# Block ends by half rows: quarter-wise down projections, a fused residual, and transposes moved between fills

**Profile.** One profiled execution on the slowest core, in us unless ns is written; L12 is line 12 of the kernel. 1 busy time (PEld: TensorE's weight loads), 2 busy tenths in 40 slices (PEclk: granted clock), 3 DMA queues, 4 the chain that ended last, 5 costly groups with the idle time before them and its releaser, 6 DMA issues.

```text
span 957.9 us, 15627 instructions
## 1 busy us (share of the span) xinstructions
PE 925.8 (97%) x6624; PEld 858.1 (90%) x6624; DVE 568.7 (59%) x645; ACT 482.9 (50%) x654; POOL 55.2 (6%) x67
## 2 busy tenths in 40 slices
PE   8999999999999989999999999999999599999996
PEld 7999998878898889999988999987998499999885
DVE  6788466895755655554543854665844745554533
ACT  6566467763645554444434644666544544444332
POOL 1000003450000000000000220000000000000000
PEclk9999999999999999999999999999999799999999
DMA  8856444235642565555555796424652355555551
GB/s 264 267 189 190 144 148 138 90 91 193 207 169 88 180 204 187 175 175 178 191 202 176 238 271 207 132 100 132 222 172 91 110 167 184 175 175 178 201 192 44
DMA packets 121061, 163.80 MB, mean 171 GB/s; under 512 B 4076, under 2 KB 106916, under 8 KB 121012
## 3 DMA queue, kind: packets, MB, share of 16 engines
q1 hardware_dynamic: 117684, 151.99, 49.0%
q0 software_dynamic: 3328, 11.10, 3.8%
HBM read 162.01 MB, written 1.07 MB: 170 GB/s over the span
## 4 chain that ended last, share of the span: by engine, by line
PE 83%; DVE 10%; ACT 4%; issue 2%; DMA 1%; SPq 0%; DVEq 0%; POOL 0%; ACTq 0%; POOLq 0%
PE bank L449 75%; DVE w_lo L1148 2%; DVE ntmp L1211 1%; PE bank L756 1%; PE bank L727 1%; DVE x L1214 1%; DVE ntmp L1190 1%; ACT ntmp L867 1%; PE bank L645 1%; PE bank L551 1%; DMA d_pair<-in_ssm_d_dram 1%; DVE stats L1179 1%; DVE stats L1181 1%; PE bank L811 1%; DMA pre_row<-in_kv_norm_g_dram 1%
## 5 line engine op out<-in xcount | busy, mean ns | idle before, releaser
L1148 DVE TENSOR_TENSOR w_lo<-w_raw,w_hi 128x2048 fp32r<-128x2048 f32 x135 | 309.1, 2294 | 215.2 <-ACT w_hi L845 215.1
L449 PE MATMUL bank<-actT_hi,w_hi 128*128 128x256 f32 x1280 | 365.5, 286 | 3.6 <-DVE actT_lo L1198 1.6
L449 PE MATMUL bank<-actT_lo,w_hi 128*128 128x256 f32 x1280 | 363.8, 284 | 0.0
L449 PE MATMUL bank<-actT_hi,w_lo 128*128 128x256 f32 x1280 | 363.7, 284 | 0.0
L845 ACT ACTIVATE w_hi<-w_raw 128x2048 fp32r<-128x2048 f32 x135 | 256.7, 1907 | 94.7 <-DMA w_raw<-in_ffn_w_down_dram 52.8
L449 PEld LDWEIGHTS bank<-actT_hi,w_hi 128*128 128x128 f32 x1280 | 246.9, 193 | 5.8 <-issue 5.0
L449 PEld LDWEIGHTS bank<-actT_lo,w_hi 128*128 128x128 f32 x1280 | 246.9, 193 | 0.1
L449 PEld LDWEIGHTS bank<-actT_hi,w_lo 128*128 128x128 f32 x1280 | 246.9, 193 | 0.0
L449 PE MATMUL bank<-w_hi,hT_hi 128*128 128x512 f32 x176 | 68.6, 390 | 0.0
L449 PE MATMUL bank<-w_lo,hT_hi 128*128 128x512 f32 x176 | 68.6, 390 | 0.0
L449 PE MATMUL bank<-w_hi,hT_lo 128*128 128x512 f32 x176 | 68.5, 389 | 0.0
(11 more groups left out here) (209 smaller groups left out, 1293.1 us busy)
## 6 DMA issues: line engine op xcount, KB each, us to landing
w_raw<-in_ffn_w_gu_dram SPq DMA_DIRECT2D x44, 1024.0 KB, 5.1
w_raw<-in_ffn_w_down_dram SPq DMA_DIRECT2D x22, 1024.0 KB, 4.9
w_raw<-in_ssm_w_in_dram SPq DMA_DIRECT2D x20, 1024.0 KB, 5.4
w_raw<-in_mem_w_kv_dram SPq DMA_DIRECT2D x16, 1024.0 KB, 5.5
w_raw<-in_ssm_w_out_dram SPq DMA_DIRECT2D x8, 1024.0 KB, 5.0
w_raw<-in_mem_w_q_dram SPq DMA_DIRECT2D x8, 1024.0 KB, 5.4
w_raw<-in_mem_w_o_dram SPq DMA_DIRECT2D x8, 1024.0 KB, 5.0
w_raw<-in_w_kv_dram SPq DMA_DIRECT2D x8, 1024.0 KB, 5.6
```

Of the source, the lines that this page charges most:

```text
L449: ins = pe.matmul(dst, a, b, start=first and n == 0, stop=last and n == len(passes) - 1, skip_group_check=True)
L1148: dve.tensor_tensor(lo[:, s, :], raw[:, s, :], hi[:, s, :].bitcast(F32), ALU.subtract).then_inc(w_lo_done, 1)
```

**Old kernel.**

| what | value |
|---|---|
| median of three runs | 960.06 us |
| the profiled execution's own time | 959.71 us |
| its span in the trace | 957.9 us |
| TensorE (PE) busy | 925.8 us, 97% |
| VectorE (DVE) busy | 568.7 us, 59% |
| ScalarE (ACT) busy | 482.9 us, 50% |
| share of PE in the chain that ended last | 83% |
| share of DVE, ACT in that chain | 10%, 4% |
| PE waiting for `ntmp` of line 1190, whole run | 17.1 us in 9 waits, the longest 5.7 us |
| mean granted TensorE clock | 0.989 |

**Task.**

```python
def rmsnorm(x, g):
    y = x * lax.rsqrt(jnp.mean(x * x, axis=-1, keepdims=True) + EPS)
    return y * g

def memory_cross_attention(u, mem_n, w_q, w_kv, w_o):
    ...
    return o @ w_o

def swiglu(u, w_gu, w_down):
    gate, up = jnp.split(u @ w_gu, 2, axis=-1)
    return (jax.nn.silu(gate) * up) @ w_down

for i in range(DEPTH):
    u = rmsnorm(x, mix_pre_g[i])
    ...
    x = x + rmsnorm(h, mix_post_g[i])
    u = rmsnorm(x, mem_pre_g[i])
    x = x + rmsnorm(memory_cross_attention(u, mem_n, mem_w_q[i], mem_w_kv[i], mem_w_o[i]), mem_post_g[i])
    u = rmsnorm(x, ffn_pre_g[i])
    x = x + rmsnorm(swiglu(u, ffn_w_gu[i], ffn_w_down[i]), ffn_post_g[i])
```

**Modification.**

- `m_part` does the last two units in quarters (tokens by column half): the first tokens' left 512 columns, then their right 512, then the second tokens'. The weight slots of the last two units are both released in the last quarter.
- The sum of squares is taken per half row, each half as soon as it is there; the first half is kept beside the second and enters the logarithm as its bias.
- VectorE multiplies the projection by the post gain per half while it waits for the statistic, and then scales and adds to `x` in one fused operation per half. Before, it was a scaled product over the row and an addition over the row.
- `x`, `u` and the final store are signalled per half row.
- In `turn` with fills the first tokens' transposes come behind half a unit instead of a whole one; two halves come before the second tokens' transposes, and one behind.
- The copies of the first tokens' transposes go between the second tokens' statistics, and the rounding of the third unit ahead goes behind the second tokens' normalised rows on VectorE.
- In layer 1 the table load for silu goes ahead of the second tokens' copies.

```diff
@@ -334,6 +334,10 @@
             return 4 + 4 * n + (2 * t + after if POST_TURN[n] is not None else t)
 
+        def sums_in(c, half):
+
+            return c + 1 if c < 4 else 2 * (c - 4) + 5 + half
+
         def last_unit(name):
...
@@ -381,9 +385,11 @@
                 load(u)
             for t in range(ST):
-                sp.wait_ge(x_ready, 2 * len(POST_GAIN) - 1 + t)
-                sp.dma_start(out[0, t * P:(t + 1) * P, :], x[:, t, :]).then_inc(stored, 16)
-            sp.wait_ge(stored, 16 * ST)
+                for half in range(2):
+                    sp.wait_ge(x_ready, 4 * (len(POST_GAIN) - 1) + 2 * t + half + 1)
+                    cols = slice(half * 512, half * 512 + 512)
+                    sp.dma_start(out[0, t * P:(t + 1) * P, cols], x[:, t, cols]).then_inc(stored, 16)
+            sp.wait_ge(stored, 16 * 2 * ST)
 
...
@@ -515,37 +521,47 @@
                 n = last_unit(name) - U[(name, 0)] + 1
 
-                steps = [(i, t) for i in range(n - 2) for t in range(ST)] + [(i, t) for t in range(ST) for i in (n - 2, n - 1)]
-                for i, t in steps:
-                    u = U[(name, i)]
-                    if t == 0:
-                        ready(i)
-                        pe.wait_ge(w_lo_done, u + 1)
-                    elif i == 0 and last_y:
-                        last_y()
-                    for r in range(MR):
-                        k = i * MR + r
-                        ah, al = act_hi[:, k, t * P:(t + 1) * P], act_lo[:, k, t * P:(t + 1) * P]
-                        for half in range(2):
-                            cols = slice(r * D + half * 512, r * D + half * 512 + 512)
-                            wh, wl = hi[:, u % SLOTS, cols], lo[:, u % SLOTS, cols]
-                            ins = product(bank[:, 4 + 2 * t + half, :], [(ah, wh), (ah, wl), (al, wh)],
-                                          k == 0, k == n * MR - 1)
-                    if t == ST - 1:
-                        ins.then_inc(w_used, 1)
-                    elif i == n - 1:
-                        ins.then_inc(m_half, 1)
+                def part(i, t, half, r):
+
+                    u, k = U[(name, i)], i * MR + r
+                    ah, al = act_hi[:, k, t * P:(t + 1) * P], act_lo[:, k, t * P:(t + 1) * P]
+                    cols = slice(r * D + half * 512, r * D + half * 512 + 512)
+                    wh, wl = hi[:, u % SLOTS, cols], lo[:, u % SLOTS, cols]
+                    return product(bank[:, 4 + 2 * t + half, :], [(ah, wh), (ah, wl), (al, wh)], k == 0, k == n * MR - 1)
+
+                for i in range(n - 2):
+                    ready(i)
+                    pe.wait_ge(w_lo_done, U[(name, i)] + 1)
+                    for t in range(ST):
+                        if t and i == 0 and last_y:
+                            last_y()
+                        for r in range(MR):
+                            for half in range(2):
+                                ins = part(i, t, half, r)
+                    ins.then_inc(w_used, 1)
+                for t in range(ST):
+                    for half in range(2):
+                        for i in (n - 2, n - 1):
+                            if t == 0 and half == 0:
+                                ready(i)
+                                pe.wait_ge(w_lo_done, U[(name, i)] + 1)
+                            for r in range(MR):
+                                ins = part(i, t, half, r)
+                            if t and half:
+                                ins.then_inc(w_used, 1)
+                        if not (t and half):
+                            ins.then_inc(m_quarter, 1)
 
             def turn(k, name=None, i=0):
 
 
-                if name:
-                    fill(name, i)
                 for t in range(ST):
-                    if name and t:
-                        fill_half(name, i + 1, 0)
-                    pe.wait_ge(u_ready, 2 * k + t + 1)
+                    if name:
+                        if t:
+                            fill_half(name, i, 1)
+                        fill_half(name, i + t, 0)
                     for half in range(2):
+                        pe.wait_ge(u_ready, 4 * k + 2 * t + half + 1)
                         for q in range(4):
...
@@ -862,6 +878,21 @@
                     done[0] += 1
 
+            def statistic_halves(c, t, src, first, second):
+
+                for half, (s, count) in enumerate((first, second)):
+                    cols = slice(half * 512, half * 512 + 512)
+                    act.wait_ge(s, count)
+                    act.activation(ntmp[:, t, cols], src[:, cols], ACT.Square,
+                                   accum_out=stats[:, 0 if half else 6, c:c + 1]).then_inc(sum_ready, 1)
+                    act.wait_ge(sum_ready, sums_in(c, half))
+                    if half == 0:
+                        own.mark(act.activation(stats[:, 7, c:c + 1], stats[:, 6, c:c + 1], ACT.Identity, bias=eps_col, scale=1.0 / D))
+                own.wait()
+                own.mark(act.activation(stats[:, 1, c:c + 1], stats[:, 0, c:c + 1], ACT.Ln, bias=stats[:, 7, c:c + 1], scale=1.0 / D))
+                own.wait()
+                act.activation(stats[:, 2, c:c + 1], stats[:, 1, c:c + 1], ACT.Exp, scale=-0.5).then_inc(stat_ready, 1)
+
             def statistic(c, t, src):
...
@@ -870,8 +901,8 @@
                 act.activation(stats[:, 2, c:c + 1], stats[:, 1, c:c + 1], ACT.Exp, scale=-0.5).then_inc(stat_ready, 1)
 
-            def turn(k, dst):
-                for t in range(ST):
+            def turn(k, dst, tokens=range(ST)):
+                for t in tokens:
                     for half in range(2):
...
@@ -910,18 +941,17 @@
                 act.preload_act_table_set("natural_log_exp_and_others")
                 last = last_unit(M_OF_POST[n])
-                act.wait_ge(m_half, n + 1)
-                statistic(stat_col(n, 0, 0), 0, msum[0])
-                hi_upto(last + 2)
+                statistic_halves(stat_col(n, 0, 0), 0, msum[0], (m_quarter, 3 * n + 1), (m_quarter, 3 * n + 2))
+                if units_ahead(n) > last + 2:
+                    hi_upto(last + 2)
                 if POST_TURN[n] is not None:
-                    act.wait_ge(x_ready, 2 * n + 1)
-                    statistic(stat_col(n, 0, 1), 0, x[:, 0, :])
-                act.wait_ge(w_used, last + 1)
-                statistic(stat_col(n, 1, 0), 1, msum[1])
-                hi_upto(units_ahead(n))
+                    statistic_halves(stat_col(n, 0, 1), 0, x[:, 0, :], (x_ready, 4 * n + 1), (x_ready, 4 * n + 2))
+                statistic_halves(stat_col(n, 1, 0), 1, msum[1], (m_quarter, 3 * n + 3), (w_used, last + 1))
                 if POST_TURN[n] is not None:
-                    act.wait_ge(x_ready, 2 * n + 2)
-                    statistic(stat_col(n, 1, 1), 1, x[:, 1, :])
+                    turn(POST_TURN[n], actT_hi, [0])
+                    statistic_halves(stat_col(n, 1, 1), 1, x[:, 1, :], (x_ready, 4 * n + 3), (x_ready, 4 * n + 4))
+                if units_ahead(n) > last + 2:
+                    hi_upto(units_ahead(n))
 
...
@@ -1059,7 +1089,8 @@
                 u0, v0 = U[(name, 0)], V_OF[(name, 0)]
                 a0, d0 = FREED[v0][1] - 1, FREED[v0 + 1][1] - 1
-                act.preload_act_table_set("silu_and_others")
+                if layer == 0:
+                    act.preload_act_table_set("silu_and_others")
 
...
@@ -1125,12 +1156,13 @@
             norms(3)
             copy_out("v1", 2)
-            turn(6, actT_hi)
+            turn(6, actT_hi, [1])
             copy_out("v1", 3)
             memory_attention(1)
             m_part("wo1")
             norms(4)
-            turn(7, actT_hi)
+            act.preload_act_table_set("silu_and_others")
+            turn(7, actT_hi, [1])
             hi_upto(U[("gu1", 0)] + 1)
...
@@ -1169,11 +1201,21 @@
                 return bank[:, b, :].rearrange("p (c n) -> p c n", n=S)
 
-            def inverse_rms(c):
-
-                total, _, r, v, step, result = [stats[:, n, c:c + 1] for n in range(6)]
-                dve.wait_ge(sum_ready, c + 1)
-                own.mark(dve.tensor_scalar(v, total, -0.5 / D, -0.5 * EPS, ALU.mult, ALU.add))
+            def inverse_rms(c, gains=None):
+
+                total, _, r, v, step, result, total0, _, v0 = [stats[:, n, c:c + 1] for n in range(9)]
+                dve.wait_ge(sum_ready, sums_in(c, 0))
+                if c < 4:
+                    own.mark(dve.tensor_scalar(v, total, -0.5 / D, -0.5 * EPS, ALU.mult, ALU.add))
+                else:
+                    own.mark(dve.tensor_scalar(v0, total0, -0.5 / D, -0.5 * EPS, ALU.mult, ALU.add))
+                    if gains:
+                        gains(0)
+                    dve.wait_ge(sum_ready, sums_in(c, 1))
+                    own.wait()
+                    own.mark(dve.tensor_scalar(v, total, -0.5 / D, v0, ALU.mult, ALU.add))
+                    if gains:
+                        gains(1)
```

(64 more changed lines are left out.)

**Predicted.** TensorE is busy for 97% of the span, so the change counts only where it waits at block ends and behind its last product. 5.0 + 3.2 + 1.7 = 9.9 us gained gives 950.2 us, between 947.0 and 954.5.

**After the run.** Change in run time: -0.16%.

The changed kernel takes 958.61 us (median of 17 runs, 956.36 to 959.91), the kernel before 960.04 us in its 17 runs (958.76 to 960.9). The ratio is 0.9984, 95% interval 0.9977 to 0.999: faster by 0.16%, 1.4 us, where 950.2 us had been predicted. The profiled execution took 959.06 us, its span is 957.3 us (957.9 before), its mean granted clock 0.992.

The account below looks back on a forecast made before the run.

Parts of the forecast that it names:

- four block ends with fills: At the first four block ends, TensorE's wait for the second tokens' rows goes: about 1.25 us each, 5.0 us in all.
- the program's end: At the last end, post gain leaves the chain, one fused pass replaces two, half a row's store remains: 1.7 us.
- The two halves of the second tokens' rows: At ends with fills, they come about 9.1 and 9.8 us after the projection's end instead of 11.1; TensorE wants them at 9.8.
- The place of the rounding: On VectorE, a 2.28 us weight rounding between the second tokens' residual and normalised rows causes the 1.3 us waits.
- The fifth end: No fill, whole chain exposed; overlapped halves, transposes starting on the half and earlier first tokens' copies give 3.2 us.
- the starts: At the fifth end, first tokens' rows start at 748.0 instead of 749.5, the second's at 755.2 instead of 756.3.
- the first tokens' copies as done before: At the fifth end, these copies are done before the second tokens' transposes; counted within the 3.2 us.
- the clock would stay at half rate: At the fifth end, the halved clock probably stays, as over 5 us idle remains before the second transposes.

**Why the prediction was wrong.**

The prediction was 950.2 us, 9.9 us of gain: 5.0 us at four block ends with fills, 3.2 us at the fifth, 1.7 us at the program's end. The kernel took 958.61 us against 960.04 us, 1.4 us of gain. The direction was right, and the six block ends gained 8.9 us, but two costs outside them took most of that back, 4.3 and 3.1 us in the traces; neither was a term of the sum.

**The main cause: a side effect of the larger table.** The statistics grew from six rows to nine, 384 bytes in each partition. That moved every buffer behind them, and with them the stationary operand (the one that TensorE loads ahead of each product) of four of the six projections at the block ends, from a start of 128 modulo 256 bytes to 0. Their products then follow one another in 232 ns (237 ns in one of them) instead of 227 ns, 816 products in all, about 4.5 us (by the mean intervals 5.4 ns more for 720 of them and 6.3 ns more for 96). The two projections whose operand had not moved stayed at 227 ns. With the old addresses put back and all of the change kept, the kernel took 954.62 us and every projection ran at 227 ns. With the larger table alone in the old kernel it took 964.2 us beside 959.57 us. Whether the remainder of that address itself counts, or its difference from the moving operand's, is open. The prediction spoke only of the order of work and never asked what else the grown `stats` line moves. That step was missing, not mis-sized.

**The second cost: TensorE ran into a wait that it had been too late to meet.** The prediction took each gain at a block end as kept to the end. Behind the third one VectorE waits for the transfer of a norm's gain row before it rounds the next weights. TensorE lost 0.3 us on that rounding before and 1.8 us after, and a stretch of half clock followed (0.66 granted over 5 us). From the two traces this cost 3.1 us. With that one rounding moved ahead of the wait, on top of the old addresses, the kernel took 951.59 us instead of 954.62 us, and the wait and the clock's fall there were both gone. With both costs taken out the gain is 8.0 us (951.59 beside 959.57 us) where 9.9 had been predicted; of the 1.9 us that are still missing about 1.6 are the fifth block end's sum, below.

**The four ends with fills (independent products that TensorE can do while it waits): right.** It was said that a weight rounding of 2.28 us between the second tokens' residual and their normalised rows made TensorE wait 1.3 us at each, and that the change would end this, about 1.25 us each. All four waits are gone, and TensorE gained 1.4, 1.5, 1.4 and 1.1 us. The two halves of the second tokens' rows were to be there 9.1 and 9.8 us after the projection's end; at the first end they were there after about 9.0 and 9.7 (a start at 262.93 us and 1.41 us for both, the projection's end at 254.69). The place of the rounding was right too. With the rounding back in its old place, the old addresses, and the half rows and the fused residual kept, TensorE waited 2.0 to 2.2 us at each of the four and the kernel took 964.79 us. How much of the gain the half rows and the fused residual make wasn't measured.

**The fifth end, which has no fill: the starts right, the sum wrong.** The first tokens' rows were to start at 748.0 us and the second's at 755.2 us. They started at 749.72 and 756.87 us, and TensorE was 1.7 us late there for other reasons, which leaves 748.0 and 755.2. But from the old 756.27 us that is a gain of 1.1 us, with 0.6 us more because the transposes start on the first half row: 1.7 us, where the prediction wrote 3.2 and didn't say what makes up the rest. The measured gain is 1.6 us. It also named the first tokens' copies as done before, but those cost nothing on the path before the change either. From the second tokens' transposes to the next product it takes 3.6 us before (757.61 to 761.17) and after (757.68 to 761.24). That the clock would stay at half rate there was right: 0.50 (1.2 of 2.4 GHz) in the stretch behind the rows, in both.

**The program's end: right.** Predicted 1.7 us, measured 1.9 us.

**The start.** The first projection begins 0.8 us later in the changed kernel's trace, when the transfer of a small parameter lands later. The old kernel with only the larger table began 0.6 us later too, and among the traced kernels with the change in them it began between 16.9 and 18.0 us, against 16.8 before the change. The one that began at 16.9 differs from the changed kernel, which began at 17.6, only by the buffers of those stationary operands lying 256 bytes further up. So this cost isn't a fixed part of the change; what sets it is open.

The measured parts add up: 5.4 us at the four ends, 1.6 and 1.9 us at the fifth and the last, less 4.3 us from the slower products (by the starts in the trace), 3.1 us in the query projection and 1.0 us ahead of the first of the slower projections, make 0.5 us. The span shrank by 0.6 us.

The Trainium skill, "TensorE: Matmul & The Clock Gate", section "Step-by-step: what each phase is for", says that TensorE reads its streaming operand and its weights through two independent ports, so that loading the next weights takes nothing from the running product. In these runs the address of the stationary operand alone changed the distance between products, 227 against 232 ns, though one weight load takes 188 ns in both. Taken by itself that rule would have the interval not depend on where the weights lie. It does here, and the measurement decides. The Trainium skill, "SBUF — State Buffer", section "Operand start alignment", asks that an operand start at a multiple of its element size, and says that it is a rule of legality and not of speed. All four placements keep it, and two of them are slower.

**What to carry to other kernels.**

When a change grows a buffer, list what moves behind it, and compare the start-to-start distance of products in a stretch that the change doesn't touch: some 5 ns each over 816 products undid nearly half of a real gain. Give large operands of TensorE fixed addresses that don't depend on small tables. And when TensorE is made earlier, look at the next thing it will ask for: follow each wait that is now a few tenths of a microsecond back to its transfer, since it can swallow the gain and may bring the clock down with it.

**What the runs showed of the hardware.**

- A product of 128 x 512 in float32, with its own weight load of 128 columns ahead of it, follows the last one in 227 ns when the stationary operand's region starts at 128 modulo 256 bytes, and in 232 ns when it starts at a multiple of 256, with the moving operand's slots at 128 modulo 256 in all cases. Shown at four placements, all multiples of 128 bytes. The duration in the profile's rows tells less: a median of 389 or 390 ns against 393 (395 to 396 in the one projection at 237 ns).
- Behind a wait of only 1.8 us the granted clock was 0.66 over the next 5 us (part of them at 1.2 instead of 2.4 GHz); with the wait removed it was 1.00. A short wait doesn't always do it: of four waits of 2.0 to 2.2 us in one kernel, one was followed by such a fall (0.83 over 10 us) and three by 1.00. At the fifth block end, where TensorE waits 5.8 us, it was 0.50. Among the 17 runs of the changed kernel the five with a mean clock of 0.994 took 956.4 to 957.7 us and the two with 0.989 took 959.7 and 959.9 us. With the addresses put back and the wait removed, four runs lay within 0.9 us, at a mean clock of 0.990 to 0.992, so the mean clock alone doesn't rank kernels.
